# Rotary swap: a partition shuffle on VectorE over reordered weight columns, in place of permutation matmuls

### What is the reference?

```python
x1, x2 = xf[..., :half], xf[..., half:]          # half = 32
return jnp.concatenate([x1 * cos - x2 * sin, x2 * cos + x1 * sin], axis=-1)

qa = apply_rope(qa.reshape(b, s, A_Q_HEADS, hd), positions)
ka = apply_rope(ka.reshape(b, s, A_KV_HEADS, hd), positions)
qb_rot = apply_rope(qb, positions)               # qb_raw is kept too, for the compressed keys
ks = apply_rope(ksb.reshape(b, s, B_KV_HEADS, hd), positions)
kw = apply_rope(kwb.reshape(b, s, B_KV_HEADS, hd), positions)
```

### Which lines change?

Weight columns of the turned chunks are written to `whi` and `wlo` in another order, so that the two channels of a rotation are neighbours on the partitions. The swap is then a permutation within 32 partitions, which VectorE's `stream_shuffle` does from SBUF to SBUF. The rope takes two tiles at a time, `tm` and `cq` become single buffers of a pair (they were two buffers of a tile), and the permutation matmuls, their constant and two semaphores go. The frequency and sign constants and the compressor's second weight follow the new order.

```diff
+NEIGHBOUR = [i ^ 1 for i in range(32)]
+def halves(ap):
+    return ap.rearrange("p (h x j) -> p h j x", x=2, j=32)
+def neighbours(ap):
+    return ap.rearrange("p (h j x) -> p h j x", x=2, j=32)
...
         self.two = [self.second_block() for _ in range(DEPTH)]
+        self.turned = {p["in"][s][0] for p in self.one for s in (0, 1, 2, 3, 4, 6)}
...
-                f(whi[c_ % RING][:, x:y], raw[:, c_ % RAW, x:y], ACT.Copy).then_inc(whi_ready, 1)
+                if c_ in PLAN.turned:
+                    f(neighbours(whi[c_ % RING][:, x:y]), halves(raw[:, c_ % RAW, x:y]), ACT.Copy).then_inc(whi_ready, 1)
+                else:
+                    f(whi[c_ % RING][:, x:y], raw[:, c_ % RAW, x:y], ACT.Copy).then_inc(whi_ready, 1)
...
-                v.tensor_tensor(wlo[c_ % RING][:, x:y], raw[:, c_ % RAW, x:y], whi[c_ % RING][:, x:y].bitcast(F32), ALU.subtract)\
-                    .then_inc(wlo_ready, 1)
+                w_, hi, lo = raw[:, c_ % RAW, x:y], whi[c_ % RING][:, x:y].bitcast(F32), wlo[c_ % RING][:, x:y]
+                if c_ in PLAN.turned:
+                    w_, hi, lo = halves(w_), neighbours(hi), neighbours(lo)
+                v.tensor_tensor(lo, w_, hi, ALU.subtract).then_inc(wlo_ready, 1)
...
-                t = ROPE[r]
-                dst = U1[:, PLACE[t], :] if t < 6 or t > 9 else QR[:, t - 6, :]
-                dve.wait_ge(swap_ready, 11 * L + r + 1)
-                v.tensor_tensor(tm[:, r % 2, :], bank[6 + r % 2][:, 0:S], sinT[:, :], ALU.mult).then_inc(swap_used, 1)
-                dve.wait_ge(swap_used, 11 * L + r + 1)
-                dve.wait_ge(cosmul_ready, 11 * L + r + 1)
-                v.tensor_tensor(dst, cq[:, r % 2, :], tm[:, r % 2, :], ALU.add).then_inc(rope_done, 1)
+                t, n = ROPE[r][0], len(ROPE[r])
+                src = U1[:, PLACE[t]:PLACE[t] + n, :]
+                dst = src if t < 6 or t > 9 else QR[:, t - 6:t - 6 + n, :]
+                dve.wait_ge(tile_out, t0 + ROPE[r][-1] + 1)
+                if r:
+                    dve.wait_ge(rope_done, len(ROPE) * L + r)
+                seq.link(v.stream_shuffle(tm[:, 0:n, :], src, NEIGHBOUR))
+                seq.link(v.tensor_tensor(tm[:, 0:n, :], tm[:, 0:n, :], sinT[:, :].unsqueeze(1).broadcast_to([P, n, S]), ALU.mult))
+                dve.wait_ge(cosmul_ready, len(ROPE) * L + r + 1)
+                v.tensor_tensor(dst, cq[:, 0:n, :], tm[:, 0:n, :], ALU.add).then_inc(rope_done, 1)
...
-            for r, t in enumerate(ROPE):
-                pool.wait_ge(tile_out, t0 + t + 1)
-                if r >= 2:
-                    pool.wait_ge(rope_done, 11 * L + r - 1)
-                g_.tensor_tensor(cq[:, r % 2, :], U1[:, PLACE[t], :], cosT[:, :], ALU.mult).then_inc(cosmul_ready, 1)
+            for r, pair in enumerate(ROPE):
+                t, n = pair[0], len(pair)
+                pool.wait_ge(tile_out, t0 + pair[-1] + 1)
+                if r:
+                    pool.wait_ge(rope_done, len(ROPE) * L + r)
+                g_.tensor_tensor(cq[:, 0:n, :], U1[:, PLACE[t]:PLACE[t] + n, :], cosT[:, :].unsqueeze(1).broadcast_to([P, n, S]),
+                                 ALU.mult).then_inc(cosmul_ready, 1)
...
-                for t in ROPE:
-                    if rope_step(t) == c:
-                        r = ROPE.index(t)
-                        pe.wait_ge(tile_out, t0 + t + 1)
-                        if r >= 2:
-                            pe.wait_ge(swap_used, 11 * L + r - 1)
-                        mm(bank[6 + r % 2][:, 0:S], C("swap"), U1[:, PLACE[t], :], start=True, stop=True, **g32)\
-                            .then_inc(swap_ready, 1)
```

### Where does the old version spend its time?

The page is one execution under the profiler, slowest core; times in us unless marked ns, Lnnn a source line. Parts: engine busy times, 40 slices in busy tenths (PEclk is TensorE's granted clock), DMA queues, the critical chain, the costliest instruction groups (busy, mean ns, idle before and its releaser), DMA issues.

```text
span 1697.7 us, 26081 instructions
## 1 busy us (share of the span) xinstructions
PE 1681.8 (99%) x9714; PEld 1441.0 (85%) x9714; DVE 1217.0 (72%) x1832; ACT 1030.9 (61%) x1933; POOL 694.6 (41%) x672
## 2 busy tenths in 40 slices
PE   8999999999999999999999999999999999999998
PEld 7868888889868988889888978888898888788887
DVE  7977799958868799957664757665576647576663
ACT  5687666645786766655553657554565536575543
POOL 4154166602046176506660052673066600517640
PEclk9999999999999999999999999999999999999999
DMA  8925486576807676649656636866496665357662
GB/s 242 240 72 159 135 234 192 174 223 174 208 20 207 162 204 185 214 146 248 188 185 223 202 96 155 227 177 217 142 244 182 190 227 190 108 143 218 186 211 75
DMA packets 416352, 306.70 MB, mean 181 GB/s; under 512 B 10179, under 2 KB 369013, under 8 KB 416226
## 3 DMA queue, kind: packets, MB, share of 16 engines
q1 hardware_dynamic: 415536, 304.51, 61.7%
q0 software_dynamic: 688, 0.53, 0.1%
q10 hardware_dynamic: 2, 0.00, 0.0%
HBM read 303.95 MB, written 1.05 MB: 180 GB/s over the span
## 4 chain that ended last, share of the span: by engine, by line
PE 92%; DVE 4%; ACT 1%; DMA 1%; POOL 1%; issue 1%; SPq 0%; DVEq 0%; POOLq 0%
PE bank L1537 33%; PE bank L1540 16%; PE bank L1651 9%; PE bank L1652 9%; PE bank L1653 9%; PE bank L1603 3%; PE bank L1614 3%; PE bank L1611 3%; DVE whl L959 1%; DMA raw<-in_w_in 1%; PE bank L1584 1%; PE bank L1855 1%; PE bank L1825 1%; DVE PB L1215 1%; PE bank L1573 1%; PE bank L1575 1%
## 5 line engine op out<-in xcount | busy, mean ns | idle before, releaser
L959 DVE TENSOR_TENSOR whl<-raw,whl 128x1024 fp32r<-128x1024 f32 (+2 forms) x572 | 738.8, 1315 | 171.7 <-ACT whl L593 167.1
L1537 PE MATMUL bank<-hsA,whl 128*128 128x512 f32 x2384 | 762.9, 397 | 0.7 <-DVE U L969 0.6
L593 ACT ACTIVATE whl<-raw 128x1024 fp32r<-128x1024 f32 (+2 forms) x572 | 575.4, 1029 | 161.6 <-PE bank L1653 103.9
L1540 PEld LDWEIGHTS bank<-hsA,whl 128*128 128x128 f32 x2384 | 447.9, 188 | 101.4
L1540 PE MATMUL bank<-hsA,whl 128*128 128x256 f32 x2384 | 473.0, 278 | 0.0
L1537 PEld LDWEIGHTS bank<-hsA,whl 128*128 128x128 f32 x2384 | 369.3, 189 | 6.0 <-issue 3.2
L593 ACT ACTIVATE low<-bank 128x256 f32<-128x256 f32 x390 | 145.6, 379 | 274.9 <-PE bank L1537 255.3
L1402 POOL TENSOR_TENSOR HB<-CB,UB 128x256 f32<-128x256 f32 x88 | 123.7, 1405 | 337.9 <-ACT CB L596 337.2
L1651 PE MATMUL bank<-whl,hid 128*128 128x512 f32 x528 | 205.9, 390 | 0.0
L1653 PE MATMUL bank<-whl,hid 128*128 128x512 f32 x528 | 205.4, 389 | 0.0
L1652 PE MATMUL bank<-whl,hid 128*128 128x512 f32 x528 | 205.4, 389 | 0.0
(11 more groups left out here) (227 smaller groups left out, 2033.1 us busy)
## 6 DMA issues: line engine op xcount, KB each, us to landing
raw<-in_ffn_w_up SPq DMA_DIRECT2D x176, 512.0 KB, 5.3
raw<-in_ffn_w_down SPq DMA_DIRECT2D x120, 512.0 KB, 4.6
raw<-in_w_in SPq DMA_DIRECT2D x96, 512.0 KB, 6.3
raw<-in_ffn_w_gate SPq DMA_DIRECT2D x88, 512.0 KB, 4.1
raw<-in_w_out SPq DMA_DIRECT2D x32, 512.0 KB, 4.7
raw<-in_ffn_w_down SPq DMA_DIRECT2D x24, 256.0 KB, 3.0
G<-in_norm_g SPq DMA_DIRECT2D x12, 512.0 KB, 8.1
raw<-in_cmp_w SPq DMA_DIRECT2D x8, 512.0 KB, 5.9
```

Source lines behind the costliest of these rows:

```text
L593: return nc.scalar.activation(out_, in_, func, **kw)
L959: v.tensor_tensor(wlo[c_ % RING][:, x:y], raw[:, c_ % RAW, x:y], whi[c_ % RING][:, x:y].bitcast(F32), ALU.subtract)\
L1537: return mm(out_[:, 0:2 * n], whi[slot][:, at:at + P], rhs[:, 0:2 * n], start=x == 0, stop=False, **g32)
L1540: return mm(out_[:, n:2 * n], wlo[slot][:, at:at + P], rhs[:, 0:n], start=False, stop=False, **g32)
```

### What were the times without the change?

| What | Value |
|---|---|
| profiled execution, span | 1697.7 us |
| TensorE busy | 1681.8 us (99%) |
| VectorE busy | 1217.0 us (72%) |
| ScalarE busy | 1030.9 us (61%) |
| GpSimd busy | 694.6 us (41%) |
| chain that ended last, TensorE / VectorE | 92% / 4% |
| VectorE busy tenths, slices 1 to 12 of 40 | 7, 9, 7, 7, 7, 9, 9, 9, 5, 8, 8, 6 |
| granted TensorE clock, all slices | 9 tenths or more |

### What happened to the run time?

New time over old: 1.0048, so close to no change.

The changed kernel takes 1706.72 us (1706.28 to 1708.21) against 1698.9 us before on the same chip: 7.8 us slower, ratio 1.0048 with a 95% interval of 1.0036 to 1.006. The profiled execution's span went from 1697.7 to 1704.9 us.

The account below looks back on a forecast made before the run. Early chain bound more by VectorE's splits and rope than TensorE. First layer about 6 us slower (7 strided reads, less 2.5 gaps, plus 1 to 2 waiting), second 2 faster: 4 slower, 1703 us, 8 in 10 between 1692 and 1713.

Parts of the forecast that it names:

- TensorE's gain is off the path in the first layer: Input projection, first layer: the chain runs more through VectorE's splits (18.5%) and rope than TensorE's tiles (6.7% and 3.3%).
- The second layer gets 2 us faster: Second layer: VectorE has more room, some chunks are split a layer earlier, TensorE's 5.5 us count for about 2.
- Reordered reads cost 0.65 ns an element, 7 us a layer: VectorE's weight splits: reads of raw 128 bytes apart cost 0.65 ns more per element, 7 us for 11 full splits.
- Three links of twice the width take as long as four: Rope on VectorE: a pair's two products and two sums, about 2.1 us, become three double-width links, again about 2.1 us.
- 0 to 1 us of waiting for the cosine in each pair: Rope: GpSimd's cosine product doubles and starts only when both tiles are there; estimated wait 0 to 1 us a pair.

### Why was the prediction right in time and wrong in its main reason?

**Main cause.** The change moves the swap from TensorE to VectorE, and VectorE had little time to spare: in the kernel before, it finished the input of the compressor (the matmuls that make the compressed keys and values after the input projection) 1.1 us before TensorE came to it in the first layer and 2.6 us before in the second. A pair's shuffle takes 0.73 us (0.76 with its hand-over), and five of them stand before that input in each of the two layers. With the shuffle alone left out, the changed kernel took 1698.59 us against 1698.47 us of the kernel before (ratio 1.0000, 0.9990 to 1.0009); with it 1706.72 us. Without the shuffle the whole loss of 7.8 us is gone.

**"TensorE's gain is off the path in the first layer": right.** It was read from the chain of the first 110 us, where VectorE's splits had 18.5% and TensorE's tiles 6.7% and 3.3%. With the permutation matmuls simply taken out of the old kernel, 11 us of TensorE's time, the kernel took 1697.61 us against 1698.47 us, a ratio of 0.9987 to 1.0006 that isn't parted from no change. With dead matmuls of that size put into the changed kernel it took 1705.39 us, no slower than without. A TensorE that is 98 to 99% busy by the page could thus be unloaded or loaded by 11 us with no effect clear of the noise: unloaded, it comes earlier to the compressor and waits there, 4.9 and 4.8 us in the changed kernel.

**"The second layer gets 2 us faster": wrong, though such a gain was there without the shuffle.** From the end of the first layer's compressor to the start of the second's, the profiled executions took 349.0 us before, 346.1 us with the permutation matmuls alone taken out, 346.6 us in the changed kernel without its shuffle, and 350.3 us in the changed kernel: the five shuffles took 3.7 us. Behind the compressor's start another 2.7 us were lost. The forecast gave VectorE more room there, but its longest gap, of 2.69 us, isn't spare time: it waits for ScalarE's weight copy, which in ScalarE's program stands behind the copies of the turned keys (`KSW`), and these wait for the third pair's rope. From the timelines of ScalarE and VectorE after (start, us, engine, line, what, in brackets the idle time before it and what ended it):

```profile
421.96 1.72 ACT L601 ACTIVATE KSW<-U 64x256 f32<-64x256 f32 x4 [7.97 <-DVE U L1128]
424.62 1.93 DVE L973 TENSOR_TENSOR whl<-raw,whl 128x816 fp32r<-128x816 f32 x2 [2.69 <-ACT whl L601]
```

The chain had been looked at in the first layer only.

**"Reordered reads cost 0.65 ns an element, 7 us a layer": wrong, and this was the forecast's main term.** The estimate came from one 64 x 120 operation (357 ns) with many short runs, set against a line through longer ones; what it took for the price of the stride must be another cost of that operation, which no run here parts. An undisturbed reordered split of 1024 elements took 1.27 us against 1.21 us, 0.06 ns an element, a tenth of the estimate. ScalarE's copy went from 1.06 to 1.29 us, mostly off the path. With the old column order put back the changed kernel took 1705.01 us, ratio 1.0039 (1.0024 to 1.0054) against 1.0048. The Trainium skill (SBUF — State Buffer, section Door 1: The DMA port swizzle) has a penalty on each access that goes to a new line of 16 bytes, without a price. Here every read jumps by 128 bytes forward or 124 back; the reordered operations cost 5% more on VectorE and 22% more on ScalarE, and no run shows whether that is this penalty.

**"Three links of twice the width take as long as four": the mis-sized term that mattered.** The forecast put a pair's rope on VectorE at 2.1 us before (two sine products, two sums) and after (shuffle, product, sum), so that the shuffle came free. The new rope did take 2.10 us, against 1.96 us in the same step before. But the old figure held the second sum's 0.80 us, which was slow only because GpSimd worked beside it (0.42 us undisturbed). An undisturbed old pair took 1.58 us, from its first product to the next split in VectorE's timeline before:

```profile
54.05 0.41 DVE L1109 TENSOR_TENSOR tm<-bank,sinT 128x256 f32<-128x256 f32 x1
55.63 2.35 DVE L959 TENSOR_TENSOR whl<-raw,whl 128x1024 fp32r<-128x1024 f32 x2
```

The new one takes 2.1 us. GpSimd's disturbance did not go away; it moved. The wide cosine product now falls wholly on the weight splits: 3.45 us for two beside it, 2.36 us undisturbed, 2.89 us in the old kernel. In one step of the first layer (sums at 43.42 to the next at 50.98 us, against 42.19 to 49.02 before) VectorE needs 7.56 us instead of 6.83, of which 0.57 us are the four splits (4.86 instead of 4.29); without the shuffle, with the splits as slow, it needs 6.77. So the wider products and sums won about as much as the wider cosine product cost, and the shuffle is the rest. The Trainium skill (VectorE: DVE Perf Modes, section The perf-mode tier table) gives about 2400 ns for a shuffle of 2048 elements and no faster mode; scaled by elements that is an estimate of 600 ns for 512, and the trace has 732 ns.

**"0 to 1 us of waiting for the cosine in each pair": it did not appear.** From the second pair on the three links follow each other without a gap. GpSimd's price was paid in slower splits instead.

**Not forecast: the clock.** TensorE's standstill of almost 5 us a layer is followed by about 6 us at the lower level, 1.2 GHz. In the second layer the same stretch, from the same start at 442.33 us, ended 1.2 us earlier when the dead matmuls shortened the wait to 1.9 us and the clock stayed up. The Trainium skill (TensorE: Matmul & The Clock Gate, Part 1) also has the clock set by how busy the engine was; the traces agree in that the clock is 0.50 behind the long waits and 1.00 in the old kernel.

So 1706.72 us lay within the range and on the forecast side, but by luck: the forecast 4 us had been summed from a term that hardly exists (strided reads) and a gain that did not come (second layer), with the term that decided (the extra pass on VectorE) put at nothing. What stays open: the exact split of the loss behind the compressor's start (2.0 and 2.7 us) between the lower clock and VectorE's weight parts that come late; and the disturbance by GpSimd was read from the traces alone.

### What carries over to other kernels?

Moving work off the busiest engine helps only if that engine's next wait isn't for the engine that takes the work; look for the first place where the two meet again (here the compressor's input) and ask who comes there last, in every layer. Price an operation by undisturbed rows of its own shape, since a slow row may hold another engine's disturbance that the change will only move. When the busiest engine gets spare time, follow it to where it will stand still, and count the slower matmuls after the standstill.

### What did the runs show of the hardware?

- Float32 reads with 128 bytes from element to element in one of its two inputs cost VectorE's subtraction 5% (1.27 against 1.21 us for 128 x 1024), ScalarE's copy 22% (1.29 against 1.06 us).
- A shuffle within 32 partitions of 128 x 512 float32 takes 0.73 us, slightly more than a two-input operation of that size (0.69 us); loading its pattern shows as 0.01 us.
- GpSimd's product of 128 x 512 beside VectorE's splits takes 2.14 us and costs two of them 1.1 us together (3.45 against 2.36 us).
